# Three plain fp32 output units per feed-forward stage (groups 2, 4, 7) in place of four (3, 6, 9, 10)

## The chip, the cores and the metric

The kernel runs on the 8 cores of one Trainium2 chip. Each core computes its own 64 of 512 prompt tokens (with 6 tokens before them, and up to 2 single sample tokens: 72 rows in all; the mixer of layer 0 works on the tokens ahead of them too) and loads all weights itself; no core waits for another. The time is the device time of the slowest core in microseconds. On a core, TensorE (PE) multiplies, ScalarE (ACT) and VectorE (DVE) do the elementwise work, GpSimd (POOL) a little of it, and SyncE (SP) issues the loads. The engines run side by side, each through a list of its own in fixed order, and wait for each other by semaphores.

## The reference

One inference step of a two-layer decoder trunk of width 1024. A layer is a mixer, a residual with a layer norm, a gated feed-forward network with a convolution of width 3 in it, and again a residual with a layer norm. Layer 0 mixes by gated linear attention and retention, layer 1 by a short gated convolution. Cut to what matters here:

```
def conv_ffn(x, s_ffn, w_in, w_dw, b_dw, w_out):
    u = x @ w_in                                  # 1024 -> 2 * 2816
    c, s_ffn = causal_dwconv(u, s_ffn, w_dw, b_dw)
    a, g = jnp.split(c, 2, axis=-1)
    return (jax.nn.silu(g) * a) @ w_out, s_ffn    # 2816 -> 1024
for layer in range(2):
    x = layer_norm(ALPHA * x + mixer(x)) ; x = layer_norm(ALPHA * x + conv_ffn(x))
```

All of it is fp32.

## The kernel before

**Split products.** A product of fp32 operands is made in one of two ways. Split: each operand is written as a leading part (rounded to the format fp32r, `_hi`) and the rest (`_lo`), and PE sums three fp32r products, hi x hi, lo x hi and hi x lo (`products`, L620 to L624). For the weights ACT makes the leading part (L1001) and DVE the rest (L1215), each from the whole unit. Plain: PE multiplies the raw fp32 operands (`project_plain`, L844 to L850), which needs neither ACT nor DVE, nor the two parts of h that `parts_of_h` (L1540) makes on DVE.

**Units.** The weights come as 100 units of 1 MB, each 128 x 2048 fp32, loaded by SP in one order (L541) into a ring of raw slots, 9 from the first feed-forward stage on. A unit's load waits until the unit that had its slot nine units earlier is used up on PE. The leading parts have a ring of their own, of 7 slots, in which plain units take none.

**A feed-forward stage** has 11 groups of 256 hidden features and 33 units, here numbered 0 to 32 in their order. Row group i (two in-units) gives u for group i; three row groups later the out-unit of group i is multiplied by its hidden features h and added to the output. So the units go 0 to 5 (row groups 0 to 2), then twice an in-unit and once an out-unit for row groups 3 to 10 (out-units 8, 11, 14, 17, 20, 23, 26, 29 of groups 0 to 7), and at the end the out-units 30, 31 and 32 of groups 8, 9 and 10. `PLAIN_GROUPS` names the groups whose out-units are plain; both stages use the same.

**From a row group to h.** PE finishes row group r; ACT copies it from PSUM (`copy_rows`, L1141); PE turns it to features on partitions (L935); ACT writes the newest tap of the convolution (`newest`, L1169); DVE adds the other taps (`conv`, L1525 and L1529); ACT computes the gate's silu (`gate`, L1174); DVE multiplies (`hidden`, L1536) and, unless the group is plain, makes the two parts of h (L1544, L1546). Then PE can run the out-unit.

**What sets the order.** Each engine's list is written out by loops of its own, and the splits of weights stand between the other work by a count: `split_to(n)` splits all units below n that are not yet split, and skips plain ones. The two calls in the feed-forward loops are these, with `NQ` = 11, `LAG` = 3, `AHEAD` = 7:

```
# ACT, L1157, in step i behind copy_rows(i), gate(i-2), newest(i-1)
split_to(U_FFN[l] + 2 * i + max(0, i - LAG) + 1 + AHEAD + {NQ - 2: 1, NQ - 1: -2}.get(i, 0))
# DVE, L1516, in step i behind hidden(i-2), conv(i-1)
split_to(U_FFN[l] + (2 * i + max(0, i - LAG) + 1 + AHEAD if i < NQ - 2 else 3 * NQ + min(0, i - NQ)))
```

In step 9 ACT's limit is unit 32, the last one. DVE's limit is unit 30 in step 9, 31 in step 10 and 32 in step 11. Behind the first feed-forward stage DVE splits one unit of the short-convolution stage (L1472) and then starts the norm, which reads the two halves of the output from PSUM (L1480).

Of the kernel before, what the change touches and what calls it, by code (L numbers as in the profile page):

```python
# [87 lines left out]
def ffn_out_units(l):  # L88

    at, out = U_FFN[l], []  # L90
    for i in range(NQ + LAG):
        at += 2 * (i < NQ)
        if i >= LAG:
            out.append(at)
            at += 1
    return out


PLAIN_GROUPS = (3, 6, 9, 10)
PLAIN = {ffn_out_units(l)[i] for l in range(DEPTH) for i in PLAIN_GROUPS}  # L100


# [173 lines left out]
def build(nc, x_slots, x_rows, w_low, w_units, gate_up, vecs_in, tabs_in, masks_in, gla_in, ret_in, ln_rows, ret_rows, gla_row,  # L276
# [4 lines left out]
    def sem(name):  # L281
        if name not in made:
            made[name] = ctx.enter_context(nc.semaphore(name))
        return made[name]
# [18 lines left out]
    with ctx:  # L303
# [130 lines left out]
        h_ready, out_done, x_ready = sem("h_ready"), sem("out_done"), sem("x_ready")  # L434
        plain_group = [i in PLAIN_GROUPS for i in range(NQ)]
        plain_group = plain_group + [False] * N_GROUPS + plain_group
# [1295 lines left out]
```

## Time and profile before

| | |
|---|---|
| median of 3 runs | 434.25 us (433.0 to 434.38) |
| the profiled execution | 433.6 us, span 431.8 us (the 8 cores: 429.8 to 431.8 us) |
| busy share of the span | PE 95%, DVE 81%, ACT 61%, POOL 4% |
| weights' queue | 109.94 MB, 76.2% of the 16 DMA engines' span |
| L1215, splits on DVE | 128.7 us for the 57 of one kind of buffers, 2284 ns each |
| L850, plain out-units on PE | 64 records, 8 to a unit, 592 ns each |

A busy share is an average over stages with different limits, so the stages are read one by one: the mixer of layer 0 until about 157 us, the first feed-forward stage until 265, the short convolution until 319, the second feed-forward stage until 424, then the last norm. A matmul's record overlaps the next one's, so that what a group of matmuls costs is read from start to start. The same holds for DVE and ACT, whose records overlap by some 0.1 us.

### The profile page before, as it was taken

To read this page: it belongs to the slowest core of one execution; us is meant where nothing else is said; L and a number is where in the kernel's file an instruction comes from. 1 tells how busy PE (TensorE), PEld (TensorE's weight loads), DVE (VectorE), ACT (ScalarE), POOL (GpSimd) and SP (SyncE) were. 2 spreads that over 40 slices of the span, in tenths; PEclk is the share of its full clock that TensorE was granted. 3 is DMA by queue.
4 is the path that set the end of the run, shared out by engine and by line. 5 is a ranking of instruction groups with operands and counts; after the bars stand their busy time and mean duration, and the time that the engine had idled before them with its cause. 6 is when DMAs were issued, how large, how long until landed. Compare 5 with 4: busy or idle time off the path is not lost.

```text
span 431.8 us, 6451 instructions; the slowest of 8 cores (429.8 to 431.8 us)
## 1 busy us (share of the span) xinstructions
PE 412.1 (95%) x2466; PEld 300.1 (69%) x2466; DVE 349.9 (81%) x642; ACT 263.8 (61%) x334; POOL 18.0 (4%) x36
## 2 busy tenths in 40 slices
PE   8899999999999999989999999999979999999992
PEld 8799998999999765656556554766745655556550
DVE  2457965886734679999999868899999999999945
ACT  3468522450435554899688855687737997688640
POOL 4000100000120000100000000000000000000000
PEclk9899999999999999999999999999999999999998
DMA  7999920231409999999999999999999999999600
GB/s 150 326 336 335 291 104 0 99 126 43 155 36 257 336 333 350 361 303 331 342 340 343 345 343 342 290 346 338 345 340 306 356 332 342 350 344 344 222 10 26
DMA packets 17713, 114.62 MB, mean 265 GB/s; under 512 B 2189, under 2 KB 2453, under 8 KB 5010
## 3 DMA queue, kind: packets, MB, share of 16 engines
q1 hardware_dynamic: 16306, 109.94, 76.2%
q0 software_dynamic: 1376, 4.26, 3.0%
q8 instruction: 20, 0.33, 0.3%
q14 instruction: 11, 0.09, 0.1%
HBM read 112.35 MB, written 1.84 MB: 264 GB/s over the span
## 4 chain that ended last, share of the span: by engine, by line
PE 57%; DVE 35%; issue 3%; ACT 3%; DMA 2%; SPq 0%; ACTq 0%; DVEq 0%
PE ps L622 14%; PE ps L623 14%; PE ps L624 14%; DVE w_lo L1215 13%; DVE late_lo L1215 7%; PE ps L850 6%; DMA xp_raw<-x_slots 2%; DVE u L1529 2%; DVE u L1525 1%; DVE x_tok L1493 1%; DVE xn L1489 1%; DVE ln_stats L1481 1%; DVE xn L1480 1%; ACT w_hi L1001 1%; PE ps L765 1%
## 5 line engine op out<-in xcount | busy, mean ns | idle before, releaser
L1215 DVE TENSOR_TENSOR w_lo<-w_raw,w_hi 128x2048 fp32r<-128x2048 f32 x57 | 128.7, 2284 | 21.4 <-ACT w_hi L1001 21.3
L1001 ACT ACTIVATE w_hi<-w_raw 128x2048 fp32r<-128x2048 f32 x57 | 107.8, 1914 | 10.9 <-DMA w_raw<-w_units 10.9
L622 PE MATMUL ps<-w_hi,xp_hi 128*128 128x256 f32 (+1 forms) x280 | 82.3, 294 | 0.3 <-DVE w_lo L1215 0.3
L623 PE MATMUL ps<-w_hi,xp_lo 128*128 128x256 f32 (+1 forms) x280 | 79.6, 284 | 0.0
L624 PE MATMUL ps<-w_lo,xp_hi 128*128 128x256 f32 (+1 forms) x280 | 79.5, 284 | 0.0
L622 PE MATMUL ps<-w_hi,x_hi 128*72 128x512 f32 (+1 forms) x140 | 54.7, 391 | 1.3 <-DVE late_lo L1215 0.7
L624 PE MATMUL ps<-w_lo,x_hi 128*72 128x512 f32 (+1 forms) x148 | 55.6, 376 | 0.0
L623 PE MATMUL ps<-w_hi,x_lo 128*72 128x512 f32 (+1 forms) x140 | 53.2, 380 | 0.0
L622 PEld LDWEIGHTS ps<-w_hi,xp_hi 128*128 128x128 f32 (+1 forms) x280 | 51.3, 183 | 2.2 <-DVE w_lo L1215 0.6
L623 PEld LDWEIGHTS ps<-w_hi,xp_lo 128*128 128x128 f32 (+1 forms) x280 | 51.4, 183 | 0.1
L624 PEld LDWEIGHTS ps<-w_lo,xp_hi 128*128 128x128 f32 (+1 forms) x280 | 51.3, 183 | 0.0
L1146 ACT ACTIVATE u_tok<-ps,tabs 72x512 f32<-72x512 f32 (+1 forms) x30 | 19.4, 653 | 31.5 <-PE ps L624 26.9
L1215 DVE TENSOR_TENSOR late_lo<-late_raw,w_hi 128x2048 fp32r<-128x2048 f32 x14 | 31.8, 2282 | 0.0
L622 PEld LDWEIGHTS ps<-w_hi,x_hi 128*72 128x72 f32 x140 | 19.8, 141 | 13.9 <-issue 2.4
L622 PE MATMUL ps<-w_hi,h_hi 128*72 128x512 f32 x60 | 24.1, 402 | 4.9 <-DVE h_lo L1546 3.9
L624 PEld LDWEIGHTS ps<-w_lo,x_hi 128*72 128x72 f32 x148 | 20.9, 141 | 11.1
L622 PE MATMUL ps<-late_hi,x_hi 128*72 128x512 f32 (+1 forms) x76 | 28.6, 376 | 0.0
L1169 ACT ACTIVATE u<-ps,vecs 128x72 f32<-128x72 f32 x88 | 28.5, 403 | 0.0
L623 PE MATMUL ps<-late_hi,x_lo 128*72 128x512 f32 (+1 forms) x76 | 28.1, 369 | 0.0
L1001 ACT ACTIVATE w_hi<-late_raw 128x2048 fp32r<-128x2048 f32 x14 | 26.6, 1912 | 1.9 <-DMA late_raw<-w_units 1.8
L623 PEld LDWEIGHTS ps<-w_hi,x_lo 128*72 128x72 f32 x140 | 19.8, 141 | 11.2 <-issue 0.9
L624 PE MATMUL ps<-late_lo,x_hi 128*72 128x512 f32 (+1 forms) x68 | 25.9, 381 | 0.0
(255 smaller groups left out, 677.4 us busy)
## 6 DMA issues: line engine op xcount, KB each, us to landing
w_raw<-w_units SPq DMA_DIRECT2D x72, 1024.0 KB, 13.8
late_raw<-w_units SPq DMA_DIRECT2D x27, 1024.0 KB, 14.2
rows<-ln_rows POOLq DMA_DIRECT2D x8, 288.0 KB, 11.3
xp_raw<-x_slots SPq DMA_DIRECT2D x4, 512.0 KB, 11.1
w_raw<-w_units SPq DMA_DIRECT2D x2, 512.0 KB, 9.1
tabs<-tabs_in SPq DMA_DIRECT2D x1, 817.0 KB, 18.1
ret_new<-f_r POOLq DMA_DIRECT2D x1, 768.0 KB, 10.1
ss_r<-ret_in SPq DMA_DIRECT2D x1, 512.0 KB, 12.7
```

The source lines that it names most:

```text
L622: e.matmul(out, hi, wh, start=start, stop=False)
L623: e.matmul(out, lo, wh, start=False, stop=False)
L624: return e.matmul(out, hi, wl, start=False, stop=stop)
L765: mm = e.matmul(ps[:, 4, i * DV:(i + 1) * DV], kr_tok[:, c, i * RDK:(i + 1) * RDK], v, start=(c == 0 and i == 0), stop=(c == LAST), skip_g ...
L850: mm = e.matmul(ps[0:NT, ACCUM[i], :], h[:, kk + f, :], w[:, f, i * HALF:(i + 1) * HALF], start=kk + f == 0, stop=kk + f == NF - 1)
L1001: e.activation(lead_of(n), raw(n), ACT.Copy).then_inc(hi_made, 1)
L1146: e.activation(u_tok[:, r % 4, 0:tiles * P], ps[0:NT, ROWS[r % 2], 0:tiles * P], ACT.Copy, scale=tab("is_token", NT)).then_inc(rows_copied, 1)
L1169: e.activation(u[:, i % 3, f, :], b[:, f, :], ACT.Identity, bias=vec("ffn_w%d" % l, 3 * NU + 4 * i + f), scale=vec("ffn_w%d" % l, 2 * NU + ...
L1215: e.tensor_tensor(low(n), raw(n), lead_of(n).bitcast(F32), ALU.subtract).then_inc(lo_made, 1)
L1480: link(e.scalar_tensor_tensor(xn[:, s], x_tok[:, s], ALPHA, ps[0:NT, ACCUM[i], :], ALU.mult, ALU.add))
L1481: ins = e.bn_stats(ln_stats[:, i, :], xn[:, s])
L1529: ins = e.scalar_tensor_tensor(t[:, f, 2:W], b[:, f, 0:W - 2], vec(wl, 4 * i + f), t[:, f, 2:W], ALU.mult, ALU.add)
```

## The change

The set of plain groups becomes (2, 4, 7). In each of the two feed-forward stages the out-units 14, 20 and 29 are now plain, and 17, 26, 31 and 32 are split: three plain units in place of four.

```diff
-PLAIN_GROUPS = (3, 6, 9, 10)
+PLAIN_GROUPS = (2, 4, 7)
```

Nothing else is edited; the counts of `split_to` stay, and what they skip differs. At the end of the first feed-forward stage ACT's list changes as follows, from the splits of step 9 to the copy of row group 10 (`u_tok`) and the gate of group 8 (`act_g`); `w_raw` and `late_raw` are the raw slots, `w_hi` and `late_hi` those of the leading parts.

```order
 L1001 ACTIVATE late_hi<-late_raw 128x2048
 L1001 ACTIVATE w_hi<-late_raw 128x2048
+L1001 ACTIVATE w_hi<-w_raw 128x2048
 L1146 ACTIVATE u_tok<-ps,tabs 72x512
 L1174 ACTIVATE act_g<-u 128x144
```

The two splits ahead of the copy were those of units 29 and 30; now there are three, of units 30, 31 and 32.

DVE's list at the same place before, from the convolution of group 9 to the split of the next stage's first unit (`u` is the convolution, `h` the hidden features):

```order
L1525 SCALAR_TENSOR_TENSOR u<-ps,vecs,u 128x69 x4
L1526 TENSOR_TENSOR u<-u,past 128x4x2
L1529 SCALAR_TENSOR_TENSOR u<-ps,vecs,u 128x68 x4
L1536 TENSOR_TENSOR h<-u,act_g 128x144
L1525 SCALAR_TENSOR_TENSOR u<-ps,vecs,u 128x69 x4
L1526 TENSOR_TENSOR u<-u,past 128x4x2
L1529 SCALAR_TENSOR_TENSOR u<-ps,vecs,u 128x68 x4
L1536 TENSOR_TENSOR h<-u,act_g 128x144
L1215 TENSOR_TENSOR w_lo<-w_raw,w_hi 128x2048
```

And now, from the convolution of group 9 to `hidden` of group 10, with `h_hi` and `h_lo` the two parts of h:

```order
L1525 SCALAR_TENSOR_TENSOR u<-ps,vecs,u 128x69 x4
L1526 TENSOR_TENSOR u<-u,past 128x4x2
L1529 SCALAR_TENSOR_TENSOR u<-ps,vecs,u 128x68 x4
L1215 TENSOR_TENSOR late_lo<-late_raw,w_hi 128x2048
L1536 TENSOR_TENSOR h<-u,act_g 128x144
L1544 CAST h_hi<-h 128x144
L1546 TENSOR_TENSOR h_lo<-h,h_hi 128x144
L1525 SCALAR_TENSOR_TENSOR u<-ps,vecs,u 128x69 x4
L1526 TENSOR_TENSOR u<-u,past 128x4x2
L1529 SCALAR_TENSOR_TENSOR u<-ps,vecs,u 128x68 x4
L1215 TENSOR_TENSOR w_lo<-w_raw,w_hi 128x2048
L1536 TENSOR_TENSOR h<-u,act_g 128x144
```

The split of unit 31 has come between the convolution of group 9 and `hidden` of group 9, that of unit 32 between the convolution of group 10 and `hidden` of group 10; each `hidden` is now followed by the two parts of h. Behind the last row shown come the parts of h of group 10 and, as before, the split of the next stage's first unit. The second feed-forward stage has the same order, without that last split.

## Rows read from the trace of the kernel before

**Rows 1.** Page, chain that ended last, by engine:
```profile
PE 57%; DVE 35%; issue 3%; ACT 3%; DMA 2%; SPq 0%; ACTq 0%; DVEq 0%
```

**Rows 2.** Windows, core 4: start:end, length, busy us of each engine, clock, DMA:
```profile
core 4: us, PE busy (x) PEld busy (x) DVE busy (x) ACT busy (x) POOL busy (x), PEclk, DMA share, GB/s
14.00:18.00 4.00, 3.22 (x17) 2.86 (x18) 3.18 (x3) 2.31 (x3) 0.00 (x0) 0.65 1.05 311
187.00:190.00 3.00, 1.32 (x9) 0.83 (x8) 2.93 (x7) 3.00 (x7) 0.00 (x0) 1.00 1.01 309
271.00:318.00 47.00, 44.16 (x253) 31.13 (x252) 45.07 (x65) 34.30 (x28) 0.56 (x1) 1.00 0.99 331
367.00:417.00 50.00, 49.94 (x220) 29.22 (x221) 45.34 (x84) 35.90 (x60) 0.00 (x0) 1.00 0.78 272
```

**Rows 3.** Timeline, DVE, second feed-forward stage: start, us, line, output<-inputs, [idle before]:
```profile
348.23 0.30 DVE L1536 TENSOR_TENSOR h<-u,act_g 128x144 f32<-128x144 f32 x1
...
349.06 0.87 DVE L1525 SCALAR_TENSOR_TENSOR u<-ps,vecs,u 128x69 f32<-128x69 f32 x4
...
350.76 2.28 DVE L1215 TENSOR_TENSOR w_lo<-w_raw,late_hi 128x2048 fp32r<-128x2048 f32 x1
352.96 2.28 DVE L1215 TENSOR_TENSOR w_lo<-w_raw,w_hi 128x2048 fp32r<-128x2048 f32 x1
```

**Rows 4.** Timeline, PE, first feed-forward stage:
```profile
207.58 0.43 PE L622 MATMUL ps<-w_hi,h_hi 128*72 128x512 f32 x1 [0.49 <-DVE w_lo L1215]
...
254.86 0.43 PE L622 MATMUL ps<-w_hi,h_hi 128*72 128x512 f32 x1
...
257.68 3.59 PE L850 MATMUL ps<-late_raw,h 128*72 128x512 f32 x8
261.11 3.60 PE L850 MATMUL ps<-w_raw,h 128*72 128x512 f32 x8
```

**Rows 5.** Timeline, ACT, end of the first feed-forward stage:
```profile
246.41 1.92 ACT L1001 ACTIVATE w_hi<-late_raw 128x2048 fp32r<-128x2048 f32 x1
251.78 0.68 ACT L1146 ACTIVATE u_tok<-ps,tabs 72x512 f32<-72x512 f32 x1 [3.45 <-PE ps L624]
```

**Rows 6.** Line 541, load of unit 32 of the first stage alone:
```profile
L541 SPq DMA_DIRECT2D w_raw<-w_units x1: 327/327/327, 237.0 to 237.0; - x1
...
DMA to landing us min/median/max: 15.1/15.1/15.1
```

**Rows 7.** Line 541, load of unit 32 of the second stage alone:
```profile
L541 SPq DMA_DIRECT2D w_raw<-w_units x1: 327/327/327, 396.5 to 396.5; - x1
...
DMA to landing us min/median/max: 13.0/13.0/13.0
```

**Rows 8.** Timeline, DVE, end of the first feed-forward stage:
```profile
252.77 0.31 DVE L1536 TENSOR_TENSOR h<-u,act_g 128x144 f32<-128x144 f32 x1 [1.63 <-ACT act_g L1174]
...
253.97 0.88 DVE L1525 SCALAR_TENSOR_TENSOR u<-ps,vecs,u 128x69 f32<-128x69 f32 x4 [0.27 <-ACT last_sb L1170]
...
259.68 0.31 DVE L1536 TENSOR_TENSOR h<-u,act_g 128x144 f32<-128x144 f32 x1 [0.46 <-ACT act_g L1174]
259.90 2.28 DVE L1215 TENSOR_TENSOR w_lo<-w_raw,w_hi 128x2048 fp32r<-128x2048 f32 x1
...
264.74 0.68 DVE L1480 SCALAR_TENSOR_TENSOR xn<-x_tok,ps 72x512 f32<-72x512 f32 x1 [0.23 <-PE ps L850]
```

**Rows 9.** Timeline, DVE, third norm:
```profile
319.18 0.68 DVE L1480 SCALAR_TENSOR_TENSOR xn<-x_tok,ps 72x512 f32<-72x512 f32 x1
...
320.50 0.67 DVE L1480 SCALAR_TENSOR_TENSOR xn<-x_tok,ps 72x512 f32<-72x512 f32 x1
```

**Rows 10.** Timeline, ACT, end of the second feed-forward stage:
```profile
411.26 0.68 ACT L1146 ACTIVATE u_tok<-ps,tabs 72x512 f32<-72x512 f32 x1 [3.47 <-PE ps L624]
```

**Rows 11.** Timeline, DVE, end of the second feed-forward stage:
```profile
413.45 0.88 DVE L1525 SCALAR_TENSOR_TENSOR u<-ps,vecs,u 128x69 f32<-128x69 f32 x4 [0.27 <-ACT last_sb L1170]
...
424.22 0.68 DVE L1480 SCALAR_TENSOR_TENSOR xn<-x_tok,ps 72x512 f32<-72x512 f32 x1 [0.23 <-PE ps L850]
```

## Prediction

> **What bounds the kernel now.** I read the chain of waits by engine first, then the windows by stage, then the timelines of PE, ACT and DVE around the ends of the two feed-forward stages, and last the loads one by one. The chain is 57% PE and 35% DVE [rows 1]. Which of the two it is goes by place. In the second feed-forward stage after 367 us PE is busy 49.94 of 50 us while DVE has 4.7 us free; in the short-convolution stage DVE is busy 45.07 of 47 us [rows 2]. The first feed-forward stage reads like the second. So both stages begin with DVE late (it splits the weights) and end with PE late, and the last thing on the path of a stage is its out-units 30, 31 and 32 and the norm behind them.
>
> What the reader should see in the timelines is that ACT and DVE work through one fixed list each. Near the end of a stage ACT waits for PE's last row group (3.45 us before the copy at 251.78 [rows 5], 3.47 us in the second stage [rows 10]), and DVE then runs a short relay with ACT: convolution of group 9, `hidden` 9, convolution of group 10, `hidden` 10, with waits of 0.27 to 1.63 us between them [rows 8]. None of this shows in the time, because PE meanwhile computes the out-units 31 and 32 as plain fp32, which need only the landed weights and `h`.
>
> **The change part by part.** A plain out-unit takes PE 261.11 - 257.68 = 3.43 us, a split one 257.68 - 254.86 = 2.82 us [rows 4]; the plain one costs PE 0.61 us more, the split one costs ACT 1.92 us [rows 5] and DVE one split, 352.96 - 350.76 = 2.20 us [rows 3], and some 0.5 us more for the two halves of h (0.83 for `hidden` with them, worked out below, less the 0.30 of `hidden` alone).
>
> Units 14, 17, 20, 26 and 29 (middle of a stage). 14, 20 and 29 become plain, 17 and 26 become split. PE pays 0.61 us for unit 14 and gets back the 0.49 us for which it waited there for that unit's split [rows 4]; 17 and 20 cancel, and so do 26 and 29. What is left by the end of row group 10 is +0.1 us; that row group itself ends about 0.5 us earlier, since the plain unit 29 comes behind it where 26 came before. On DVE and ACT the middle gets lighter first (14 goes before 17 comes), so that I cost the new splits of 17 and 26 at nothing: they lie in DVE's free time of 4.7 us in 50 [rows 2]. If that cover were gone, PE would wait for 26 by up to one split, 2.2 us.
>
> Units 31 and 32 (end of a stage). PE saves 2 x 0.61 = 1.2 us of work. But ACT's splits of 31 and 32 stand in its list ahead of the copy of row group 10, and DVE's stand one behind the convolution of group 9, ahead of `hidden` 9, and the other behind the convolution of group 10, ahead of `hidden` 10. Queued behind them is all that PE's last two units wait for.
>
> First stage, step by step. The load of unit 32 is issued at 237.0 and lands 15.1 us later, at 252.1 [rows 6]; ACT splits it until 252.1 + 1.9 = 254.0, and only then copies row group 10, at 254.0 in place of 251.78 [rows 5], +2.2 us. From that copy to the convolution of group 9 it is 253.97 - 251.78 = 2.2 us [rows 5, 8], so that starts at 256.2. From there DVE has no wait left, and I use its closest spacing in the trace: a convolution 350.76 - 349.06 = 1.70 us, a split 2.20, `hidden` with the two halves of h 349.06 - 348.23 = 0.83 us [rows 3]. So: convolution 9 until 257.9, split of 31 until 260.1, `hidden` 9 until 260.9, convolution 10 until 262.6, split of 32 until 264.8, `hidden` 10 until 265.7. PE then runs unit 32, until 265.7 + 2.8 = 268.5. DVE meanwhile splits the next stage's first unit, as it does at 259.90 before [rows 8], until 267.9; its first half of the norm follows, and the second half starts 320.50 - 319.18 = 1.32 us after the first [rows 9], at 269.2. Before it started at 264.74 [rows 8]. This stage ends 4.4 us later.
>
> How sure is each piece: that the load of unit 32 lands at 252.1 supposes that the DMA engines go on as they do, at a share near 1.0 [rows 2], whatever the release times; if it landed before it matters, ACT would hold nothing and row group 10 would be copied 0.5 us earlier than now (the shift of unit 29). Bounds of that piece: -0.5 to +2.2 us, and I take the row.
>
> Second stage. Its load of unit 32 lands at 396.5 + 13.0 = 409.5 [rows 7], ACT is done with it at 411.4, and the copy is at 411.26 now [rows 10]: held by 0.1 us, or, as the DMA engines run on while the cores' other work is 4.4 us late, not held and up to 0.5 us early. From convolution 9 at 413.45 [rows 11] the same six pieces (1.70 + 2.20 + 0.83, twice, 9.5 us) end at 422.9, unit 32 at 425.7, and the second half of the norm starts at 425.8 in place of 424.22 [rows 11]: +1.6, or +1.1 without the hold; I take +1.4. Here no unit of a next stage stands ahead of the norm.
>
> What lies between, the short-convolution stage, gives nothing back: DVE has 1.9 us of 47 free there [rows 2], and those wait for ACT and PE, which are as late. I bound this at 0 to 1 us and take 0.
>
> Sum: 4.4 + 1.4 = +5.8 us. The profiled execution took 433.6 us (431.8 of span and 1.8 around it), so 439.4; the median of the three runs, 434.25, stands 0.65 above it, which makes 440.0.
>
> **The rivals.**
> Only DVE is late, the copy isn't held. For it: the same load lands 13.0 us after its issue in the second stage and 15.1 us in the first [rows 6, 7], so that 2 us between landings are nothing strange. Against it: 252.1 is what this stage shows, under the load that the new kernel has too. First stage: copy at 251.3, `hidden` 10 done at 251.3 + 2.2 + 9.5 = 263.0, next unit split until 265.2, second norm half at 266.5, +1.8; second stage +1.1. In all +2.9, so 437.1.
>
> PE decides (faster). DVE's splits of 31 and 32 are covered by the waits it has in the relay, 1.63 us ahead of `hidden` 8 the longest [rows 8], and PE keeps its 0.61 us per stage and 0.49 us per stage of the recovered wait: -2.2 us, 432.0. It decides if both splits are through before the convolution of group 9 begins, that is if they stand ahead of it in DVE's list. The order of instructions says that they stand behind.
>
> The lateness is absorbed, no change. DVE or the DMA stream would have to be the only bound after the first stage, with the start of the next stage free of the norm. Loads are indeed at full share there [rows 2], but the norm's `x` feeds every matmul that follows. About 434.3.
>
> The clock falls in the new gaps of PE. In the forecast's first stage PE idles ahead of unit 31 from 258.6 (unit 30 begins at 255.8, when the halves of h 8 are there) to 260.9, 2.3 us, and ahead of unit 32 from 263.7 to 265.7, 2.0 us. The rows show 1.00 across a stretch in which PE was idle 1.68 of 3 us, and 0.65, between the levels of 2.4 and 1.2 GHz, at the start, where PE was idle 0.78 of 4 us while it waited for its first inputs [rows 2]. If the clock were at the low level for unit 32, its 2.82 us would be 5.6: +2.8 in each stage on top of the forecast, 445.6.
> The Trainium skill (TensorE: Matmul & The Clock Gate, section "Why this matters for your kernels") warns that a long idle gap between bursts of matmuls puts the array back to half rate; by that rule this rival would be the likely one, by the row with 1.68 us it would not, and the gaps here are in between.
>
> **How the numbers follow.** Forecast 0.62; only DVE late 0.18; PE decides 0.07; absorbed 0.06; the clock falls 0.07. A measurement of this kernel tells 0.3%, 1.3 us, from no change. Slower takes the first, the second and the last, 0.87; no change 0.06; faster 0.07. The range reaches from just under the second case, 436.3, to 443.0, which covers a copy held 2 us longer or part of a clock fall; the two cases below it and most of the last are left out, 0.19. The likeliest case alone spans 438.5 to 441.5.
>
> **What would show it.** In the new profile ACT's third split of its last three should end at about 254 in the first stage and the copy of row group 10 start right behind it; PE should show idle time before units 31 and 32, released by the last halves of h on DVE (`h_lo`), 1 to 2.3 us each and some 8 us over both stages; the norm's second half should start near 269.2 and near 430; the wait of 0.49 us at unit 14 should be gone. It is wrong if PE goes through units 30 to 32 without a gap, if the copy of row group 10 isn't behind a split, or if the granted clock leaves 1.00 in the last 10 us of a stage.

## The result and the profile after

The changed kernel takes 441.09 us (median of 4 runs, 440.26 to 441.97), the kernel before in the same comparison 434.31 us: a ratio of 1.0159, 95% interval 1.0142 to 1.0177, +6.8 us. The forecast was 440.0 us, range 436.3 to 443.0. (In some executions some or all cores show a lower mean clock, mostly some 0.93 where others have 0.99, and take longer; these executions are left out of the times here, and such cores out of the stage lengths.)

Lengths of stages are taken from the second half of one norm (L1480) to the second half of the next, on all 8 cores:

| kernel | first feed-forward | short convolution | second feed-forward |
|---|---|---|---|
| before | 106.05 to 106.12 | 55.75 or 56.4 to 57.0 | 103.69 to 103.75 |
| after | 110.47 to 112.30, median 111.4 | 55.74 or 56.6 to 57.0 | 104.83 to 104.87 |

So the loss lies where it was forecast: some 5.3 us in the first stage, 1.1 us in the second, nothing certain between. The page of the kernel after (chain by engine; then one group: count, busy us and mean ns, idle before it):

```profile
PE 57%; DVE 29%; DMA 6%; issue 4%; ACT 3%; SPq 0%; ACTq 0%; DVEq 0%
...
L622 PE MATMUL ps<-w_hi,h_hi 128*72 128x512 f32 x64 | 27.0, 421 | 7.2 <-DVE h_lo L1546 7.2
```

Against [rows 1] DMA has 6% of the chain in place of 2%, and DVE less: a load now stands on the path. PE waits 7.2 us for the second part of h in this group of matmuls.

ACT's timeline at the end of the first stage on the slowest core, 2, whose stage began 0.43 us earlier than the one of [rows 5]:

```profile
246.96 1.92 ACT L1001 ACTIVATE late_hi<-late_raw 128x2048 fp32r<-128x2048 f32 x1 [2.46 <-DMA late_raw<-w_units]
250.70 1.91 ACT L1001 ACTIVATE w_hi<-late_raw 128x2048 fp32r<-128x2048 f32 x1 [1.82 <-DMA late_raw<-w_units]
253.54 1.91 ACT L1001 ACTIVATE w_hi<-w_raw 128x2048 fp32r<-128x2048 f32 x1 [0.94 <-DMA w_raw<-w_units]
255.36 0.67 ACT L1146 ACTIVATE u_tok<-ps,tabs 72x512 f32<-72x512 f32 x1
```

Three splits, each begun when its load lands, and the copy of row group 10 straight behind the third. The bracket of 3.45 us, in which ACT waited for PE [rows 5], is gone: the row group had long been ready, as PE's last matmul of it began at 250.16. DVE on that core, from `hidden` of group 8 on:

```profile
256.34 0.31 DVE L1536 TENSOR_TENSOR h<-u,act_g 128x144 f32<-128x144 f32 x1 [5.15 <-ACT act_g L1174]
...
257.54 0.88 DVE L1525 SCALAR_TENSOR_TENSOR u<-ps,vecs,u 128x69 f32<-128x69 f32 x4 [0.28 <-ACT last_sb L1170]
...
259.24 2.28 DVE L1215 TENSOR_TENSOR late_lo<-late_raw,w_hi 128x2048 fp32r<-128x2048 f32 x1
261.44 0.30 DVE L1536 TENSOR_TENSOR h<-u,act_g 128x144 f32<-128x144 f32 x1
...
262.27 0.88 DVE L1525 SCALAR_TENSOR_TENSOR u<-ps,vecs,u 128x69 f32<-128x69 f32 x4
...
263.98 2.28 DVE L1215 TENSOR_TENSOR w_lo<-w_raw,w_hi 128x2048 fp32r<-128x2048 f32 x1
266.18 0.30 DVE L1536 TENSOR_TENSOR h<-u,act_g 128x144 f32<-128x144 f32 x1
...
267.01 2.29 DVE L1215 TENSOR_TENSOR w_lo<-w_raw,w_hi 128x2048 fp32r<-128x2048 f32 x1
269.21 0.68 DVE L1480 SCALAR_TENSOR_TENSOR xn<-x_tok,ps 72x512 f32<-72x512 f32 x1
...
270.53 0.67 DVE L1480 SCALAR_TENSOR_TENSOR xn<-x_tok,ps 72x512 f32<-72x512 f32 x1
```

Behind 257.54 no row has a bracket: DVE runs without a pause to the norm, 12.99 us, where it had waits before [rows 8]. PE on the same core waits for it; these are the first matmuls of units 31 and 32:

```profile
262.41 0.46 PE L622 MATMUL ps<-w_hi,h_hi 128*72 128x512 f32 x1 [2.12 <-DVE h_lo L1546]
267.15 0.45 PE L622 MATMUL ps<-w_hi,h_hi 128*72 128x512 f32 x1 [0.16 <-DVE h_lo L1546]
```

Two windows of the same core behind the first of them (start:end, length, busy us of each engine, clock, DMA share, GB/s):

```profile
262.00:264.00 2.00, 1.59 (x5) 1.02 (x6) 1.97 (x12) 0.77 (x1) 0.00 (x0) 0.74 1.05 348
264.00:266.00 2.00, 2.00 (x6) 1.05 (x6) 2.00 (x2) 1.90 (x2) 0.00 (x0) 0.50 0.99 310
```

The granted clock is 0.50, the level of 1.2 GHz, while unit 31 runs. It costs nothing here: unit 32 still waits 0.16 us for DVE. The same low stretch stands in this stage's end on all eight cores, in unit 31 on five and in unit 30 on three. The second stage's end on this core:

```profile
417.12 0.68 ACT L1146 ACTIVATE u_tok<-ps,tabs 72x512 f32<-72x512 f32 x1 [0.99 <-PE ps L624]
...
419.32 0.88 DVE L1525 SCALAR_TENSOR_TENSOR u<-ps,vecs,u 128x69 f32<-128x69 f32 x4 [0.28 <-ACT last_sb L1170]
...
428.93 0.46 PE L622 MATMUL ps<-late_hi,h_hi 128*72 128x512 f32 x1 [1.77 <-DVE h_lo L1546]
...
431.99 0.67 DVE L1480 SCALAR_TENSOR_TENSOR xn<-x_tok,ps 72x512 f32<-72x512 f32 x1
```

Here the copy still waits for PE, 0.99 us where it was 3.47 [rows 10]: nothing holds it. The relay behind it takes 12.67 us from convolution 9 to the second norm half, against 10.77 before [rows 11].

### The profile page after: what moved, and what is told of

Read it like the earlier page. It is cut to its first block, busy times and chain, and to the rows that moved or that the text cites. A ratio compares the mean times of both kernels' runs of the same rounds, so it can differ in the third digit from the quotient of the medians.

```text
span 439.2 us, 6477 instructions; the slowest of 8 cores (435.2 to 439.2 us)
## 1 busy us (share of the span) xinstructions
PE 413.7 (94%) x2474; PEld 302.0 (69%) x2474; DVE 354.9 (81%) x648; ACT 266.7 (61%) x336; POOL 18.0 (4%) x36
## 4 chain that ended last, share of the span: by engine, by line
PE 57%; DVE 29%; DMA 6%; issue 4%; ACT 3%; SPq 0%; ACTq 0%; DVEq 0%
PE ps L622 15%; PE ps L624 14%; PE ps L623 14%; DVE w_lo L1215 11%; DMA w_raw<-w_units 6%; DVE late_lo L1215 5%; PE ps L850 3%; ACT w_hi L1001 1%; DVE u L1529 1%; DVE u L1525 1%; PE ps L859 1%; DVE x_tok L1493 1%; DVE xn L1489 1%; DVE ln_stats L1481 1%; DVE xn L1480 1%
## 5 line engine op out<-in xcount | busy, mean ns | idle before, releaser
L622 PE MATMUL ps<-w_hi,x_hi 128*72 128x512 f32 (+1 forms) x148 | 56.8, 384 | 0.8 <-DVE late_lo L1215 0.8
L623 PE MATMUL ps<-w_hi,x_lo 128*72 128x512 f32 (+1 forms) x148 | 55.4, 374 | 0.0
L1215 DVE TENSOR_TENSOR late_lo<-late_raw,w_hi 128x2048 fp32r<-128x2048 f32 x15 | 34.0, 2286 | 1.1 <-ACT w_hi L1001 1.1
L622 PE MATMUL ps<-w_hi,h_hi 128*72 128x512 f32 x64 | 27.0, 421 | 7.2 <-DVE h_lo L1546 7.2
L622 PEld LDWEIGHTS ps<-w_hi,x_hi 128*72 128x72 f32 x148 | 20.9, 141 | 12.9 <-issue 2.5
L1001 ACT ACTIVATE w_hi<-late_raw 128x2048 fp32r<-128x2048 f32 x15 | 28.2, 1910 | 1.8 <-DMA late_raw<-w_units 1.8
L623 PEld LDWEIGHTS ps<-w_hi,x_lo 128*72 128x72 f32 x148 | 20.9, 141 | 11.2 <-issue 0.9
L622 PE MATMUL ps<-late_hi,x_hi 128*72 128x512 f32 (+1 forms) x68 | 26.3, 387 | 0.0
L1215 DVE TENSOR_TENSOR late_lo<-late_raw,late_hi 128x2048 fp32r<-128x2048 f32 x10 | 22.7, 2287 | 4.4 <-ACT late_hi L1001 4.4
L623 PE MATMUL ps<-w_hi,h_lo 128*72 128x512 f32 x64 | 26.1, 409 | 0.0
```

Source lines behind the costliest of these rows:

```text
L622: e.matmul(out, hi, wh, start=start, stop=False)
L623: e.matmul(out, lo, wh, start=False, stop=False)
L1001: e.activation(lead_of(n), raw(n), ACT.Copy).then_inc(hi_made, 1)
L1215: e.tensor_tensor(low(n), raw(n), lead_of(n).bitcast(F32), ALU.subtract).then_inc(lo_made, 1)
```

## The experiments

Theory: the middle units cost nothing; what costs are the splits of units 31 and 32, in two ways: ACT's copy of row group 10 is held behind unit 32's load, and DVE's two splits lengthen the relay behind that copy. Rivals: the amount of DVE's work rather than its place; the middle; the clock. Where no ratio is given, times are compared by the stages of the profiled run.

**Middle changed, ends left plain.**

```diff
-PLAIN_GROUPS = (2, 4, 7)
+PLAIN_GROUPS = (2, 4, 7, 9, 10)
```

> Plain groups (2, 4, 7, 9, 10): the middle of the changed kernel, the ends of the kernel before. Stage lengths are read from the second half of one norm to that of the next: 106.1 us (first feed-forward stage) and 103.7 us (second) before, 111.4 and 104.85 us changed (medians of the cores). Theory (the loss is all in the splits of units 31 and 32, and the middle is free): PE has one plain unit more than before, +0.61 us, less the 0.49 us of wait at unit 14, so 106.2 and 103.8 us, and a time within 0.5 us of before, 434.5. Rival A (the loss is in the middle, from where the plain units stand): the stages stay near 111 and 105 us, about 441. Rival B (the loss is PE's clock falling in the gaps): no gaps, so also near 434.5; it is told from the theory by the next three.

Measured 434.23 us, 0.9987 of before (0.9967 to 1.0007); stages 105.95 and 103.58. With the last two units plain, the whole change in the middle makes a stage 0.1 us shorter. ACT's copy at the end of the first stage:

```profile
250.02 0.68 ACT L1146 ACTIVATE u_tok<-ps,tabs 72x512 f32<-72x512 f32 x1 [1.44 <-PE ps L624]
```

That is 92.37 us after the norm, the copy's own time when no load holds it.

**Ends split, middle left as before.**

```diff
-PLAIN_GROUPS = (2, 4, 7)
+PLAIN_GROUPS = (3, 6)
```

> Plain groups (3, 6): the middle of the kernel before, the ends of the changed kernel. Theory: the copy of row group 10 is held by the load of unit 32 in the first stage as in the changed kernel, and the relay on DVE has both splits: first stage 110.5 to 112.3 us as there; in the second stage the row group ends 0.5 us later than in the changed kernel, so 104.85 + 0.5 = 105.3 us; time 441 to 441.5. Rival A (middle): PE has two plain units fewer than before, 433.0 or less.

Measured 441.65 us, 1.0162 (1.0125 to 1.0198); stages 111.34 and 105.65. The ends alone bring all of the loss. (The second stage is 0.35 us longer than expected.) This run also shows what the low clock costs while both units are split: seven cores have the low stretch at the end of the first stage, core 4 has not. Its window in unit 31, which began at 259.41:

```profile
260.00:262.00 2.00, 2.00 (x11) 1.20 (x9) 2.00 (x7) 0.91 (x2) 0.00 (x0) 1.00 1.01 365
```

From the copy to the second norm half it is 15.16 us on core 4 and 15.17 or 15.18 on the seven. The low clock in the relay costs nothing.

**One end at a time.**

```diff
-PLAIN_GROUPS = (2, 4, 7)
+PLAIN_GROUPS = (2, 4, 7, 10)   # 31 split, 32 plain
+PLAIN_GROUPS = (2, 4, 7, 9)    # 31 plain, 32 split
```

> Plain groups (2, 4, 7, 10): of the last two units only 31 is split. Theory: ACT's last split waits for unit 31's load (249.6 to 250.7 us) and holds the copy of row group 10 by 0 to 1.3 us; DVE's one split between the convolution and hidden of group 9 delays unit 31 on PE by about 1 us, and the plain unit 32 then finds its h there: first stage 105.8 to 107.2 us, second 103.6 us, time 434.0 to 435.5, no change. A rival in which each split at the end costs half of the loss: 437.5.

> Plain groups (2, 4, 7, 9): of the last two units only 32 is split. Theory: in the first stage ACT still holds the copy of row group 10 until unit 32 has landed and been split (254 to 255.4 us), and hidden 10 stands behind one split: 106.1 + 3.2 to 4.6 = 109.3 to 110.7 us; in the second stage, without a hold, PE gets to unit 32 when its h is just there: 103.6 us. Time 437 to 439. If the hold by the load of unit 32 is not what costs most in the first stage, that stage is as in the run with unit 31 split, 106 to 107 us.

With 31 alone split: 435.45 us, 1.0022 (1.0 to 1.0045); first stage 105.9 to 107.2 on five cores and 109.4 to 109.8 on three, second 103.52. With 32 alone split: 439.69 us, 1.0102 (1.0073 to 1.0131); first stage 107.4 to 111.5, median 110.66, second 103.57. The second stage is that of the run with both plain: there one split in the relay is hidden, and two aren't. In the first stage unit 32's split costs 4.5 us. ACT with 32 alone split, core 0:

```profile
251.64 1.91 ACT L1001 ACTIVATE w_hi<-w_raw 128x2048 fp32r<-128x2048 f32 x1 [4.54 <-DMA w_raw<-w_units]
253.46 0.67 ACT L1146 ACTIVATE u_tok<-ps,tabs 72x512 f32<-72x512 f32 x1
```

ACT sits 4.54 us before the load, and the copy sits behind it. Over the eight cores the copy comes 93.5 to 96.6 us after the norm, median 95.7, in place of 92.4 with both units plain: some 3.3 us are the hold. The rest is behind the copy, and most of it is the clock, which the expectation had not named. PE waits 2.07 us before unit 32 on seven cores; a window in unit 32 on core 0, and one on core 1:

```profile
266.00:268.00 2.00, 2.00 (x6) 1.18 (x5) 1.49 (x3) 0.15 (x1) 0.00 (x0) 0.50 1.00 328
```

```profile
264.00:266.00 2.00, 2.00 (x10) 1.20 (x9) 2.00 (x2) 1.96 (x2) 0.00 (x0) 1.00 1.02 373
```

On six cores the end from the copy takes 14.7 to 15.1 us, with the low level in unit 32; on the two that kept 1.00 it takes 13.90.

The two lengths with 31 alone split were a surprise; PE's timeline in unit 31 on core 3 (109.45 us), a window of it there (busy PE, clock, DMA share, GB/s), and the timeline on core 0 (105.95 us):

```profile
259.26 0.52 PE L622 MATMUL ps<-w_hi,h_hi 128*72 128x512 f32 x1 [2.10 <-DVE h_lo L1546]
260.43 0.63 PE L622 MATMUL ps<-w_hi,h_hi 128*72 128x512 f32 x1
```

```profile
260.00:262.00 2.00, 2.00 (x6) 0.50 0.97 344
```

```profile
256.32 0.45 PE L622 MATMUL ps<-w_hi,h_hi 128*72 128x512 f32 x1 [0.46 <-DVE h_lo L1546]
257.08 0.39 PE L622 MATMUL ps<-w_hi,h_hi 128*72 128x512 f32 x1
```

On core 3 PE waited 2.10 us and then ran unit 31 at 1.2 GHz (records of 0.63 us in place of 0.39): from the copy to the end it is 15.1 us on the three cores and 13.5 on the five. These 1.6 us are the clock, so the rival is real where PE has no later wait to hide it; the rest of the difference is the hold by unit 31's load, as the copy came 94.3 to 94.7 us after the norm on the three and 92.4 to 93.7 on the five.

**The hold taken away.** ACT splits 31 and 32 behind the copy.

```diff
-split_to(... + {NQ - 2: 1, NQ - 1: -2}.get(i, 0))
+split_to(... + {NQ - 2: -1, NQ - 1: -2}.get(i, 0))
```

> The changed kernel with ScalarE's splits of units 31 and 32 of a feed-forward stage issued behind the copy of row group 10, the gate of group 8 and the newest group, so that no load can hold the copy. Theory (the copy is held behind unit 32's split, and the hold is passed on): the copy comes at its own time, about 92.4 us after the norm instead of 95.3 to 97.1, and what lies behind it grows by about 0.6 us, since a later gate stands behind two splits: first stage near 108.2 us on all cores instead of 110.5 to 112.3, second stage 104.9 to 105.4, time about 438.4 us. Rival (the splits of 31 and 32 now come later by as much as the copy comes earlier, so that the output units 31 and 32 wait for their halves instead): first stage 110 us or more, time 441 us or more.

Measured 438.89 us, 1.0095 (1.0067 to 1.0124); stages 107.95 (107.9 to 108.0 on six cores, 109.0 and 109.1 on two) and 105.20 (106.52 on one core). ACT and the norm, core 0:

```profile
249.03 0.68 ACT L1146 ACTIVATE u_tok<-ps,tabs 72x512 f32<-72x512 f32 x1 [0.48 <-PE ps L624]
...
251.08 1.92 ACT L1001 ACTIVATE w_hi<-late_raw 128x2048 fp32r<-128x2048 f32 x1
252.93 1.92 ACT L1001 ACTIVATE w_hi<-w_raw 128x2048 fp32r<-128x2048 f32 x1
...
264.63 0.67 DVE L1480 SCALAR_TENSOR_TENSOR xn<-x_tok,ps 72x512 f32<-72x512 f32 x1
```

The copy comes 92.37 us after the norm and waits for PE, not for a load; the stage is 3.5 us shorter than in the changed kernel and equal within 0.1 us on six cores. The hold is shown, with its size, and so is that the spread between cores came from it. What is left of a spread goes with the clock: it is 0.50 over 263 to 265 us on core 3 (109.09 us) and 1.00 there on core 0 (107.97 us).

**The relay shortened.** DVE splits 31 and 32 ahead of `hidden` 8 and convolution 9.

```diff
-split_to(U_FFN[l] + (... if i < NQ - 2 else 3 * NQ + min(0, i - NQ)))
+split_to(U_FFN[l] + (... if i < NQ - 2 else 3 * NQ))
```

> The changed kernel with VectorE's halves of the splits of units 31 and 32 of a feed-forward stage ahead of the hidden part and the convolution of the last groups instead of between them. Theory (the relay at the end is long because the 2.2 us splits lie in the chain): the end behind the copy shrinks from 15.2 to about 13.1 us, first stage about 109.4 us, second about 102.5 us, time about 436.8 us. Rival (the amount of VectorE's work, not its place): no change, 441 us, or 442 us by the wait on the load of unit 32, which now stands ahead of the convolution of group 10.

Measured 439.53 and 439.99 us, where the kernel before took 436.57; the ratio on record, 1.0119 (1.0034 to 1.0204), has a third execution in it, of 444.66 us, and is too wide to go by. The expected 436.8 was missed. Stages 111.88 and 102.70. DVE at the end of the second stage, core 0:

```profile
417.56 2.29 DVE L1215 TENSOR_TENSOR w_lo<-w_raw,late_hi 128x2048 fp32r<-128x2048 f32 x1 [0.19 <-ACT late_hi L1001]
419.77 0.30 DVE L1536 TENSOR_TENSOR h<-u,act_g 128x144 f32<-128x144 f32 x1
...
420.60 0.88 DVE L1525 SCALAR_TENSOR_TENSOR u<-ps,vecs,u 128x69 f32<-128x69 f32 x4
...
422.85 0.31 DVE L1536 TENSOR_TENSOR h<-u,act_g 128x144 f32<-128x144 f32 x1 [0.46 <-ACT act_g L1174]
```

The second stage came as expected, 2.1 us below the changed kernel and 1.0 below the kernel before, with as many splits as the former: their place costs, not their number. The first stage missed its 109.4, in two terms. The copy came 96.6 to 98.2 us after the norm (95.3 to 97.1 in the changed kernel), because unit 32's load flew 16.6 to 18.1 us. That wasn't the edit: it first acts with DVE's split of unit 31, and unit 31's load, which has landed by then, already flew 17.5 us on the mean of the cores, against 16.1 in the changed kernel. And the end behind the copy shrank from 15.2 us only to 13.5 to 14.6, where 13.1 was expected, since the clock fell in it; a window in unit 30 on core 1:

```profile
260.00:262.00 2.00, 2.00 (x6) 1.14 (x5) 1.47 (x7) 1.15 (x5) 0.00 (x0) 0.50 1.02 348
```

PE had waited 2.05 us there, and then went through units 30 to 32 without a further wait, so that nothing hid the clock. In the second stage, where the clock stayed up, the end takes 12.6 to 12.9 us.

**Attempts at a better version.** Three dummy matmuls before the last output unit of the short convolution, and the plain units at 0, 9, 10:

```diff
-PLAIN_GROUPS = (2, 4, 7)
+PLAIN_GROUPS = (0, 9, 10)
+if j == N_GROUPS + SC_LAG - 1:
+    keep_warm(3, ROWS[1])
```

> Plain groups 0, 9, 10 (the last two units plain as in the kernel before, the third at the start of the stage, the middle all split), with three dummy matmuls on TensorE ahead of the last output unit of the short-convolution stage. If the middle costs nothing on VectorE, a plain unit costs TensorE 0.61 us more than a split one, and the wait of 1.7 us ahead of the first output unit goes with its split: first stage 103.3 to 104.2 us, second 102.0 to 102.4, short-convolution stage 55.75 us on all cores since its 2.1 us gap is filled; time about 430 us. Rival (the splits in the middle run VectorE out of its lead): 434 us or more.

Measured 435.19 us, 0.9977 (0.9954 to 0.9999): about 1 us better, with stages of 106.18, 56.95 and 103.20, not 103.3 to 104.2, 55.75 and 102.0 to 102.4. PE on core 3, first matmuls of two out-units of the first stage:

```profile
215.36 0.43 PE L622 MATMUL ps<-w_hi,h_hi 128*72 128x512 f32 x1 [0.62 <-DVE w_lo L1217]
...
252.68 0.42 PE L622 MATMUL ps<-w_hi,h_hi 128*72 128x512 f32 x1 [0.80 <-DVE late_lo L1217]
```

There are five such waits on this core, 0.38 to 0.80 us, and three on core 1, 0.36 to 0.41: the rival was right in that a middle with no plain unit runs DVE out of its lead (L1217 is its split). The short convolution is a matter of its own. In its last 10 us the clock stayed at 1.00 on all eight cores, and it still took 57.41 us on core 3. ACT there at the stage's start (`rstd` is a step of the norm), and DVE's row that waits for it:

```profile
266.16 1.91 ACT L1003 ACTIVATE w_hi<-w_raw 128x2048 fp32r<-128x2048 f32 x1 [1.80 <-DMA w_raw<-w_units]
...
269.38 0.29 ACT L1134 ACTIVATE rstd<-ln_mean,eps 72x1 f32<-72x1 f32 x1
...
269.78 0.16 DVE L1494 RECIPROCAL rstd<-rstd 72x1 f32<-72x1 f32 x1 [1.67 <-ACT rstd L1134]
```

This is the hold of the changed kernel at another place: a split that waits for its load, and a short step of the path behind it on ACT. DVE's row comes 4.11 us after the second norm half here and 2.61 on core 1, whose stage is 55.92 us; on every core the stage is that time and 53.3 to 53.4 us. One plain unit was then put back into the middle:

```diff
-PLAIN_GROUPS = (2, 4, 7)
+PLAIN_GROUPS = (0, 6, 9, 10)
```

> Plain groups 0, 6, 9, 10: as many plain units as the kernel before, with group 3's moved to group 0, where TensorE waited for VectorE, and group 6's kept, where TensorE began to wait for splits by 0.4 to 0.8 us a unit in the run with 0, 9, 10. Theory (the last two must be plain; the rest belongs where VectorE is late): the first stage keeps the 1.96 us that the run with 0, 9, 10 was ahead of the kernel before at group 4, so about 104.1 us, second about 103 us, time about 432 us. Rival (that lead is lost again at a later wait): 434.3 us, no change.

On six cores the two stages are 104.3 to 105.4 and 102.44 to 102.94, near the expected 104.1 and 103, and 1.7 and 1.3 us below the kernel before. But the ratio is 0.9993 (0.9965 to 1.0021, from only four executions of this kernel), and not the expected 432 us: no difference that can be told. The short-convolution stage took 55.8 to 58.1 us on these cores, and the slowest one decides; on five of the six DVE waits for `rstd` at its start again, 0.52 to 1.18 us. So no version here is shown to beat the kernel before by more than its 1 us.

**The clock in the gap.** Plain groups 2, 4, 7, 10 with dummies ahead of both gaps:

```diff
-PLAIN_GROUPS = (2, 4, 7)
+PLAIN_GROUPS = (2, 4, 7, 10)
+if l == 0 and i - LAG == 9:
+    keep_warm(3, ROWS[1])
+if j == N_GROUPS + SC_LAG - 1:
+    keep_warm(3, ROWS[1])
```

> Plain groups 2, 4, 7, 10 (unit 31 split, 32 plain) plus three dummy matmuls on TensorE ahead of unit 31 in the first feed-forward stage and ahead of the last output unit of the short-convolution stage, so that the 2.1 us gaps there are filled. Theory (the clock falls to its lower level for the unit behind such a gap): first stage copy plus 13.5 us on all cores, about 106.0, short-convolution stage 55.75 on all cores, time 434.3 to 434.8 us against 435.8 without the dummies. Rival (these lengths differ between cores for another reason): 435.8 us, and the same two lengths.

Measured 454.68 us, and 450.95 for the kernel before: by the rule of the first section none of these executions counts, and they say nothing on the dummies. Plain groups 0, 9, 10 without dummies (449.43 us), and first runs of the two kernels that move splits (455.78 us behind the copy, 450.28 us early on DVE), fell in the same comparison. The two with moved splits were run again, above; whether dummies win time stays open.

## Why the prediction was right, and which term was too small

**Middle at nothing:** right. The wait of 0.49 us at unit 14 [rows 4] is gone, and the middle alone makes a stage 0.1 us shorter (+0.1 was forecast). In that run row group 10 is copied 0.75 us earlier, 92.37 against 93.12 us after the norm, where 0.5 was forecast.

**The relay of the first stage:** right to 0.1 us. The forecast has 269.2 - 254.0 = 15.2 us from the copy to the second norm half; it is 270.53 - 255.36 = 15.17 on the slowest core, and 15.16 or 15.17 on each of the other seven.

**The hold of the copy:** the mechanism was right, its size was not, and this is the mis-sized term. The forecast let unit 32's load land 15.1 us after its issue, read on one core [rows 6]. On the slowest core after:

```profile
L541 SPq DMA_DIRECT2D w_raw<-w_units x1: 328/328/328, 236.5 to 236.5; - x1
...
DMA to landing us min/median/max: 17.0/17.0/17.0
```

The issue is where it was (78.2 to 78.4 us after the norm on every core of both kernels); the flight was 15.2 to 17.0 us on the eight cores, and the copy came 95.30 to 97.13 us after the norm where 95.34 was forecast. Core 4, with 15.2 us, has a first stage of 110.47; the forecast was 269.2 - 158.66 = 110.54. The time of a run is that of its slowest core, so the flight to take was the longest of eight, and the kernel before shows it. Its core 6:

```profile
L541 SPq DMA_DIRECT2D w_raw<-w_units x1: 328/328/328, 235.0 to 235.0; - x1
...
DMA to landing us min/median/max: 16.3/16.3/16.3
```

Its eight flights span 14.8 to 16.3 us. With 16.3 the sum is 1.2 us larger, 441.2. That this nearly is the measured 441.09 is in part luck, since the slowest core lost time in the short convolution too (below). The rest of the way to 17.0 is a spread between executions that one trace doesn't hold.

**The second stage:** +1.1 us; +1.4 was taken, between 1.6 with a hold and 1.1 without. The copy's bracket ends on PE: no hold, so the lower end was the true one.

**The short convolution gives nothing back:** right, but on the slowest core it took 0.8 us more, 56.59 against 55.76 of the core that the prediction read, and the forecast has no term for that. Its granted clock was 0.60 over 324 to 326 us, at the stage's end. The kernel before has such cores too (56.96 to 56.99 us), but its slowest core, the one that was read, is none of them.

**The chain of the slowest core, summed:** +6.2 (first stage), +0.8 (short convolution), +1.15 (second stage), -0.4 (earlier start), -0.4 (behind the last norm half) = +7.4 us, the difference of the spans, 439.2 - 431.8.

**PE's idle time:** half right. On the slowest core, ahead of unit 31 in the first stage it is 2.12 us (2.3 forecast), but ahead of 32 only 0.16 in place of 2.0, since unit 31 ran at the low clock and used the gap up. Ahead of 31 and 32 over both stages it is 4.4 us, not 8 (2.12, 0.16, 0.39 and 1.77).

**The rivals.** "Only DVE is late" fell for the first stage: ACT's copy has no wait for PE. It describes the second stage. "PE decides" fell: PE waits for DVE ahead of unit 31. Where the splits do stand ahead of convolution 9, as this rival asks, the second stage came out 1.0 us below the kernel before. "Absorbed" fell, as the short convolution took no less than before. "The clock falls" did occur in the first stage, on all eight cores, and with it one sign that the prediction named for being wrong (a clock below 1.00 in a stage's last 10 us). The sign was badly chosen: the low clock slowed unit 30 or 31, in time that PE would have spent waiting for DVE, and not unit 32, and the core that kept its clock in the run with the ends alone split had the same 15.16 us. The price of the rival was real elsewhere, where PE had no wait left to hide it: 1.6 us with 31 alone split, 1.2 with 32 alone. The Trainium skill (TensorE: Matmul & The Clock Gate, section "Why this matters for your kernels") warns of half rate behind a long idle gap between bursts of matmuls. The gaps here are shorter than those that it warns of, so that its rule spoke against this rival and not for it, as the prediction read it; the runs show the low clock behind some gaps of 2.1 us all the same, and not behind others (below).

## What to carry to other kernels

Whether an operation may be moved onto an engine is asked at the place where its list stands, not of its busy share: DVE and ACT had free time in these stages, yet a split that waits for a late load held the copy queued behind it, and two splits between the steps of a relay were passed on. Read such a load on every core and take the latest, since the slowest core is the time. In this kernel the units that need no other engine belong at the end of a stage, where the other engines are on the path, and a split whose load lands in time belongs ahead of the first link of a relay and not between its links. Once such a hold is found, look for the next place where a short step stands behind a split: here it was the norm's `rstd`.

## What the runs showed of the hardware

The same idle gap of PE was followed by the low clock on one core and not on another. In the kernel with ACT's splits behind the copy, first the last out-unit of the short convolution in PE's timeline on core 4 and a window of it, then the same two on core 0:

```profile
317.50 0.45 PE L622 MATMUL ps<-w_hi,h_hi 128*72 128x512 f32 x1 [2.15 <-DVE h_lo L1546]
```

```profile
318.00:320.00 2.00, 2.00 (x6) 0.50 0.97 338
```

```profile
317.00 0.45 PE L622 MATMUL ps<-w_hi,h_hi 128*72 128x512 f32 x1 [2.14 <-DVE h_lo L1546]
```

```profile
318.00:320.00 2.00, 2.00 (x10) 1.00 0.97 314
```

With 0.50 the stage takes 56.96 us, with 1.00 it takes 55.76. The kernel before has the same two lengths: 55.75 and 55.77 us on two cores with gaps of 2.15 and 2.14 us, 56.96 to 56.99 on three with gaps of 2.14 to 2.17. What decides between them isn't shown. The other finding is the flight of one 1 MB load, from issue to landing, with the DMA engines at full share. Unit 32's load is issued 78.2 to 78.4 us after the norm in eight of the kernels here; over their 64 cores it took 13.4 to 18.1 us, and 15.2 to 17.0 within the one execution of the changed kernel.
